# Reordering the low-half weight loads and the stores of partial sums in the MLP of a two-layer encoder

**Profile.** One profiled execution on the slowest core, in us unless ns is written; L12 is line 12 of the kernel. 1 busy time (PEld: TensorE's weight loads), 2 busy tenths in 40 slices (PEclk: granted clock), 3 DMA queues, 4 the chain that ended last, 5 costly groups with the idle time before them and its releaser, 6 DMA issues.

```text
span 2327.0 us, 33653 instructions
## 1 busy us (share of the span) xinstructions
PE 2272.7 (98%) x12336; PEld 2116.3 (91%) x12336; DVE 1597.6 (69%) x2657; ACT 1274.9 (55%) x2616; POOL 443.2 (19%) x512
## 2 busy tenths in 40 slices
PE   8999999999999999999999999999999999999998
PEld 7999679898999999999989995998979999999997
DVE  7988774565597856746578878726656977667456
ACT  5554435555566656646446545445455656656552
POOL 1121002300112223231111110123002122232220
PEclk9999999999999999999999999999999999999999
DMA  5554327842466586697555553288215576785974
GB/s 159 118 110 103 91 86 172 181 107 53 93 172 174 125 174 140 135 192 213 118 119 109 107 125 91 72 177 181 79 46 130 148 189 131 151 169 120 221 192 109
DMA packets 128705, 313.10 MB, mean 135 GB/s; under 512 B 14678, under 2 KB 28246, under 8 KB 128548
## 3 DMA queue, kind: packets, MB, share of 16 engines
q0 software_dynamic: 72128, 135.30, 34.3%
q1 hardware_dynamic: 55844, 175.19, 23.6%
q10 hardware_dynamic: 576, 0.52, 0.1%
HBM read 276.36 MB, written 34.60 MB: 134 GB/s over the span
## 4 chain that ended last, share of the span: by engine, by line
PE 81%; DMA 7%; DVE 6%; ACT 3%; issue 2%; POOL 1%; SPq 0%; DVEq 0%; POOLq 0%; ACTq 0%
PE G L1342 28%; PE G L1861 6%; DMA w_low<-wstream 6%; PE M L1861 6%; PE G L1872 4%; PE M L1872 4%; PE G L1909 3%; PE M L1305 2%; PE M L1306 2%; PE M L1307 2%; PE M L1342 1%; DVE tap L2078 1%; PE M L1571 1%; PE G L1785 1%; PE G L1877 1%
## 5 line engine op out<-in xcount | busy, mean ns | idle before, releaser
L635 POOL DMA_DIRECT2D wlo<-wstream x236 | 209.1, 887 | 1064.8 <-ACT wlo L687 893.1
L648 POOL DMA_DIRECT2D w_low<-wstream x192 | 180.8, 945 | 661.0 <-ACT w_low L1059 660.8
L1342 PE MATMUL G<-A_hi,whi 128*128 128x384 f32 x864 | 294.0, 340 | 9.8 <-DVE A_lo L2038 9.5
L687 ACT ACTIVATE wlo<-raw 128x512 fp32r<-128x512 f32 x220 | 138.0, 627 | 301.9 <-PE G L1342 225.1
L1342 PE MATMUL G<-A_hi,wlo 128*128 128x384 f32 x864 | 289.9, 336 | 0.0
L1342 PE MATMUL G<-A_lo,whi 128*128 128x384 f32 x864 | 285.2, 336 | 0.0
L1070 ACT ACTIVATE whi<-raw 128x384 fp32r<-128x384 f32 (+1 forms) x224 | 128.8, 575 | 120.8 <-DVE raw L2607 77.6
L1070 ACT ACTIVATE whi<-raw_b 128x384 fp32r<-128x384 f32 (+1 forms) x224 | 128.8, 575 | 111.5 <-DVE raw_b L2607 71.8
L1342 PEld LDWEIGHTS G<-A_hi,whi 128*128 128x128 f32 x864 | 163.3, 189 | 13.8 <-issue 11.8
L1342 PEld LDWEIGHTS G<-A_lo,whi 128*128 128x128 f32 x864 | 162.7, 189 | 1.0
L1342 PEld LDWEIGHTS G<-A_hi,wlo 128*128 128x128 f32 x864 | 162.9, 189 | 0.0
(11 more groups left out here) (555 smaller groups left out, 6172.6 us busy)
## 6 DMA issues: line engine op xcount, KB each, us to landing
raw<-wstream SPq DMA_DIRECT2D x172, 512.0 KB, 4.3
wlo<-wstream POOLq DMA_DIRECT2D x236, 256.0 KB, 5.3
w_low<-wstream POOLq DMA_DIRECT2D x96, 256.0 KB, 4.7
w_low<-wstream POOLq DMA_DIRECT2D x96, 192.0 KB, 3.9
down_sum<-staged POOLq DMA_DIRECT2D x48, 384.0 KB, 6.4
raw_b<-wstream SPq DMA_DIRECT2D x32, 512.0 KB, 7.0
raw_b<-wstream SPq DMA_DIRECT2D x32, 384.0 KB, 4.3
raw<-wstream SPq DMA_DIRECT2D x32, 384.0 KB, 4.4
```

The lines of the kernel that those rows point to most:

```text
L635: pool.dma_start(low, wstream[stream(L, c)][:, part], accum_op=ALU.add).then_inc(lo_in[c % 2][h], 16)
L648: pool.dma_start(w_low[i][:, 0:n], wstream[w + 2 * f + row][:, col * n:(col + 1) * n], accum_op=ALU.add).then_inc(u_lo[i], 16)
L687: act.activation(wlo[:, s, part], raw[:, s, part], ACT.Copy, scale=-1.0).then_inc(neg_done, 1)
L1342: last = mm(out, w, p[:, k, a:b], start=(k == 0 and w is w_hi and p is parts[0]), stop=(k == KT - 1 and (w is w_lo and only is None or onl ...
```

**Old kernel.**

| what | value |
|---|---|
| median of 3 runs | 2325.35 us (2322.66 to 2328.78) |
| the profiled execution, its span | 2328.78 us, 2327.0 us |
| PE busy | 2272.7 us, 98% |
| DVE busy | 1597.6 us, 69% |
| ACT busy | 1274.9 us, 55% |
| POOL busy | 443.2 us, 19% |
| DMA queue of GpSimd (q0) | 135.30 MB, 34.3% of 16 engines |
| DMA queue of SyncE (q1) | 175.19 MB, 23.6% of 16 engines |

**Computes.**

```python
def trunk(x, mem, p):
    for i in range(DEPTH):                                   # DEPTH = 2
        x = x + hybrid_mixer(rmsnorm(x, p["norm_mix"][i]), p, i).astype(x.dtype)
        x = x + memory_cross_attention(rmsnorm(x, p["norm_xattn"][i]), rmsnorm(mem, p["norm_mem"][i]),
                                       p["w_q"][i], p["w_kv"][i], p["w_o"][i]).astype(x.dtype)
        hdn = rmsnorm(x, p["norm_mlp"][i]) @ p["w_up"][i]    # 1024 -> 4096
        x = x + (jnp.square(jax.nn.relu(hdn)) @ p["w_down"][i]).astype(x.dtype)
    return rmsnorm(x, p["norm_final"])
```

**Patch.** On GpSimd, `down_out(f - 1)` is put between the second and the third `pair_low` of step `f`. On ScalarE, the negations for the next step's `w_low[0]` and `w_low[1]` move from the sections 0 and 3 to the sections 2 and 3, and that for `w_low[2]` from section 6 of the step before to section 0 of its own step. On TensorE, the wait for `w_low` moves from ahead of the low matmuls to ahead of the product's first matmul. On VectorE, one subtraction of an up step moves ahead of a `slice_low`.

```diff
--- before.py
+++ after.py
@@ -666,10 +666,11 @@
                                            accum_op=ALU.add).then_inc(y_out[r % 2], 16)
 
                 for f in range(FAST):
-                    for i in range(3):
-                        pair_low(f, i)
+                    pair_low(f, 0)
+                    pair_low(f, 1)
                     if f and is_down(f - 1):
                         down_out(f - 1)
+                    pair_low(f, 2)
                 for m in range(8):
                     low_halves(L, C_MLP + m)
 
@@ -1143,8 +1144,10 @@
                                 act.wait_ge(raw_in[s], 16 * (L * LOADS[s] + MLP_LOADS[s] + FAST // 2 + 1))
                             act.activation(wlo[:, s, part], raw[:, s, part], ACT.Copy, scale=-1.0).then_inc(neg_done, 1)
                             act.activation(whi[:, s, part], raw[:, s, part], ACT.Copy).then_inc(hi_done, 1)
-                        if f < FAST - 1 and n in (0, 3):
-                            pair_neg(f + 1, n // 3)
+                        if f and n == 0:
+                            pair_neg(f, 2)
+                        if f < FAST - 1 and n in (2, 3):
+                            pair_neg(f + 1, n - 2)
                         if late and n == 0:
                             slice_high(f - 1, 3, 5, (u_sq, hidden_count(L, f - 1, 1, 1) + 1))
                         if late and n == 1:
@@ -1180,8 +1183,6 @@
                                 hidden_high(f, 0, 1, 2, 3)
                                 act.wait_ge(u_sq, hidden_count(L, f, 1, 1) + 1)
                                 hidden_high(f, 1, 0, 0, None)
-                        if f < FAST - 1 and n == 6:
-                            pair_neg(f + 1, 2)
 
                 def end_chunk(m):
 
@@ -1839,6 +1840,8 @@
                         if n not in OPENS:
                             pe.wait_ge(*((u_p1, V + 1), None, (u_u2, V + 1), (u_p5, V + 1), (u_c, 3 * U + 3))[n - 2])
                         pe.wait_ge(u_hi, 7 * (L * PAIRS + 4) + j + 1)
+                        if n in (0, 3, 6):
+                            pe.wait_ge(u_lo[n // 3], 16 * (U + 1))
                         out = bank[BANKS[n]][:, 0:HALF_T]
                         added = n not in OPENS
 
@@ -1864,9 +1867,7 @@
                         elif newest:
                             pe.wait_ge(u_hh, made + (1, 3, 4, 5, 6, 6, 7)[n])
                         mm(out, high(end), src(0, end), start=False, stop=False, skip_group_check=added)
-                        if n in (0, 3, 6):
-                            pe.wait_ge(u_lo[n // 3], 16 * (U + 1))
-                        else:
+                        if n not in (0, 3, 6):
                             pe.wait_ge(u_dlo, L * LOWS + 28 + 4 * f + (1, 2, None, 3, 4)[n - 1])
                         for k in range(blocks_k):
                             mm(out, low(k), src(0, k), start=False, stop=False, skip_group_check=added)
@@ -2694,8 +2695,8 @@
                             tt(raw_[1], h_buf[2], raw_[0], ALU.subtract).then_inc(u_h, 1)
                         if is_up(f) and n == 6:
                             dve.wait_ge(u_h, made + 4)
+                            tt(raw_[2], raw_[5], raw_[1], ALU.subtract).then_inc(u_h, 1)
                             slice_low(f, 0, 1)
-                            tt(raw_[2], raw_[5], raw_[1], ALU.subtract).then_inc(u_h, 1)
                             tt(raw_[4], raw_[5], h_buf[2], ALU.subtract).then_inc(u_h, 1)
                             slice_low(f, 1, 3)
                         if f and is_up(f - 1):
```

**Outcome.** The edit cost 1.6% of the run time.

The changed kernel takes 2360.58 us (2358.19 to 2362.62), beside 2324.01 us for the kernel before in the same comparison: ratio 1.0157, 95% interval 1.0132 to 1.0184. It is 36.6 us slower, where 22 us faster was forecast.

A forecast was written before the change was run, and what follows sets the result against it. TensorE was taken to bound the MLP's fast steps except at twelve w_low stops costing about 48 us; better order could win at most 35 us, two thirds counted, about 22 us: 2303 us, range 2286 to 2330.

The forecast's parts named there:

- the stores could go earlier: Down steps with accumulating stores: first store goes once its sums are made, second 1 to 2 us earlier, third w_low behind them.
- the transfer engines had time left over at the start of a step: Down steps with accumulating stores: DMA 0.89 busy, at most 2.9 us a pair from better order, 35 us in twelve pairs.
- the moved subtraction is worth little: Moving one subtraction ahead of a slice_low was said to be worth little; no size was given.
- the first w_low issued "about 3 us" later: Cost against the change: the first w_low is negated two products later, about 3 us.
- asked for "about 1.2 us" earlier: Cost against the change: TensorE waits for the first w_low ahead of the product's high matmuls, about 1.2 us earlier.
- stops spread over more steps, but short: TensorE's stops for w_low were expected shorter, over more steps, short enough to keep the clock; no size of their own.
- The rival that was named: First w_low 2 us late in all 24 steps with accumulating stores (48 us), clock loss another 20 us: 2345 us; slower: 0.15.
- 0.89 of 26.0 us, 23.1 us: Two down steps take 26.0 us with DMA engines 0.89 busy: 23.1 us of transfers, so at most 2.9 us a pair winnable.

**Why the prediction was wrong.**

**The main cause.** The change holds two parts that cost time and one that gains it, and the two together cost more than apart. ScalarE negates the first w_low of a step two products later, and TensorE asks for it one product's high matmuls earlier. With the negation put back alone the kernel took 2309.25 us, with the wait put back alone 2316.67 us, with both put back 2294.20 us, and as changed 2360.58 us; the kernel before took 2321.78 us beside the first three and 2324.01 us beside the last. Set against the run with both put back, each taken from its own kernel before, the later negation costs 22.5 us (27.6 - 5.1), the earlier wait 15.1 us (27.6 - 12.5), and both 64.2 us (27.6 + 36.6): 26.6 us more than the sum.

**Why they compound.** Take the up step of the trace. In the kernel before, the first w_low of the next step was issued 5.4 us after the step's start (769.01 less 763.59) and landed 4.1 us later, so it was there after 9.5 us. A step without a stop takes 14.59 us, and the low matmuls wanted it 1.22 us behind that, at 15.8: a slack of 6.3 us. The change takes 3.2 us of it by the later issue, 1.2 us by the earlier wait, and 2.4 us by a longer landing: issued 8.6 us after the start and 6.52 us on its way, it is there after 15.1 us. With the wait ahead of the product the half is wanted at 14.59, and TensorE stops for 0.5 us; with the wait at the low matmuls it is wanted at 15.8, and TensorE does not stop. In this step each move alone stayed inside the slack, and only both went past it.

In tighter steps the later negation alone goes past it. Ahead of the second down step of the second chunk the first w_low was there 8.3 us after the start of the step before (issued after 4.58 us, 3.76 us to land). After the change it is there after 13.2 us (7.52 and 5.72), where that step took 11.46 us. Six such stops, one in each of the last three chunks of both layers, make 10.2 us; the kernel before had none there.

Over the whole kernel the stops for w_low are 4.2 us in 12 with both put back, 10.9 us in 17 with the early wait alone left, 24.8 us in 27 with the late negation alone left, and 55.9 us in 39 with both, where the kernel before has 27.8 us in 12. With both, a stop also delays the next issue: the transfer is part of a loop that a step goes round, from product 3 to ScalarE, the transfer and the next step. Transfers of w_low make 10% of the chain of work that ended last, for 6% before. TensorE's idle time rose by 30.3 us of the 31.4 us that the profiled span grew.

**What the prediction had right.** It said that the stores could go earlier and that the transfer engines had time left over at the start of a step, worth about 22 us. The order of the stores, with the third w_low negated one section later and everything else as before, took 2294.18 us beside 2322.37: 28.2 us. Stops for w_low fell from 27.8 to 6.0 us, and the mean granted clock rose from 0.992 to 0.999. This part was right and a little under-sized. It also said that the moved subtraction is worth little; putting it back changed the time from 2294.20 to 2294.18 us.

**The step that failed.** The prediction sized two costs nearly right: the first w_low issued "about 3 us" later (3.2 us measured in the up step) and asked for "about 1.2 us" earlier (1.22 us). From them it expected stops spread over more steps, but short, within a net gain of 22 us. Two things went wrong. It put nothing on the landing, and the landing grew from 4.1 to 6.52 us, so that the half came 5.6 us later in the step. And it never set the costs against the slack of a step, for an up step least of all, since it looked at the down steps with stores only. In that up step the two costs it named would have left 1.9 us of 6.3; with the longer landing they leave none.

Nor did it price the earlier wait by itself. In the kernel before, that wait alone took 2345.48 us beside 2321.78, 23.7 us slower, because twelve stops were there already and each became 1.2 us longer by what had run ahead of it. The later negation alone took 2330.80 us beside 2322.37, 8.4 us slower.

**The rival that was named.** It had the later w_low late in all 24 steps with stores, by 2 us each, and the clock falling more often: 2345 us. The first half came true, more widely and with shorter stops (39, 1.4 us in the mean). The second did not: the mean granted clock was 0.994 after the change and 0.992 before. The loss against the kernel before is waiting, not the clock. Against the kernel with both moves put back (0.998) the clock has a share: TensorE's busy time is 13.9 us longer (2273.8 for 2259.9), of 67.9 us between the profiled spans.

**The transfer and its queue.** The 256 KB of a w_low in an up step took 6.52 us to land after the change and 4.1 us before; it adds to what is there, and others were in flight. The Trainium skill, DMA: Bandwidth & Descriptors, section "Anatomy of one DMA — SWDGE (gpsimd) path", puts a transfer that GpSimd issues at about 2.0 us plus the bytes over 436 GB/s. By that it would land in an estimated 2.6 us; the trace does not agree in either kernel, and the measurement decides.

GpSimd stands still for the staged rows, 59.0 us in 24 waits of the changed kernel and in none of the kernel before, with the third w_low behind them in program order (us, times, longest):

```profile
POOL down_sum L665 <- DVE staged L2645: 59.0, 24, 2.5
```

The same section of the Trainium skill says that a wait for a semaphore is served on the issuing engine before dispatch, and the transfer engines take their queues as they come; these waits on GpSimd agree.

**Why the later negation costs less in the old order.** It costs 8.4 us there and 22.5 us in the new order; the stops grow by 5.6 us (27.8 to 33.4) and by 20.6 us (4.2 to 24.8). In the twelve places where the kernel before stopped, the first w_low landed 14.4 us after the start of the step before, in the mean; with the later negation alone it was issued 4.0 us later there and landed after 14.8 us. So the later issue cost next to nothing in these places: their stops fell from 27.8 to 21.0 us, while 18 short new ones elsewhere made 12.4 us. In the new order it landed there after 12.5 us with the early negation and 13.8 us with the late one.

**What stays open.** Why the landing grew by 2.4 us was not tested. Two things changed beside it in the trace: SyncE's two loads of later weights were issued 2.66 us behind the transfer in the kernel before and 0.49 us ahead of it after the change, and the next w_low followed after 4.55 us before and after 1.46 us now.

**What to carry to other kernels.**

Before a producer is moved later or a wait earlier, add up one period: issue after the step's start, plus the landing, against the moment at which the next step asks. Take the landing with what else is in flight at the new moment, as it need not stay what it was (4.1 us became 6.52). Where two moves draw on the same slack, price them together; in one step each can be free alone. And a wait belongs directly ahead of the first instruction that reads the data: moved ahead of the high matmuls by itself, it cost 23.7 us here.

**What was not expected of the hardware.**

The busy time of the transfer engines was no fixed amount of work. The prediction took 0.89 of 26.0 us, 23.1 us, as the least that a pair of down steps needs; in the better order the pair ran in 21.89 us at a share of 1.00.

A stop of about 2 us did not always lower TensorE's clock. Windows of the changed kernel, two up steps that follow a stop of 2.31 and of 2.01 us ahead of their first product:

```profile
755.31:771.53 16.22, 16.22 (x84) 16.22 (x85) 6.27 (x11) 7.21 (x14) 2.67 (x3) 0.89 0.68 167
...
852.54:867.33 14.79, 14.79 (x85) 14.52 (x85) 6.44 (x12) 7.21 (x14) 2.86 (x4) 1.00 0.85 175
```

The first lost 1.6 us to the clock (16.22 for 14.59), the second nothing to it.
